# Opening of a hybrid encoder layer: the first chunk's projections behind its tiles, late rows behind the weights, and GpSimd casting keys and values

### Which function is being tuned?

```python
h = rmsnorm(x, norm_g)
q, k, v, ga, u, gb, mg = split(h @ w_in)
att = stick_breaking(q, k, v)            # 8 heads x 128, strictly causal, no softmax
pb = multi_scale_pool(u, buf, ...)       # trailing means of 2/4/8/16 frames minus self, x w_pool, x pool_scale
y_a = (att * silu(ga)) @ w_br_a
y_b = (pb * silu(gb)) @ w_br_b
m = sigmoid(mg[:D]) * y_a + sigmoid(mg[D:]) * y_b
x = rmsnorm(x + m @ w_out, final_g)
```

### What was edited?

- In the opening, rows 0 to 3 are loaded at once; rows 4 to 15 wait until the first weights have landed. There are 11 buffers for row tiles instead of 8. A chunk's projections of head 0 are placed directly behind its four tiles. For the first sequence ScalarE, not VectorE, copies the transposed tile into `hT`.
- The first pooling weights (slot 2) and `w_pool` are loaded among the first pairs of attention. The pooling halves of the first sequence come one head later.
- The stored pooling rows are loaded in the opening, to another place, and transposed behind the opening's projections, not at the start of the second sequence.
- VectorE writes keys and values once, to the float32 staging buffer; GpSimd casts them from there to `ktokb` and `vtok`, and a semaphore counts the casts. A staging buffer is written again only when its store and its cast are done.
- The next pooling weights are asked for behind the window sums on GpSimd, not ahead of them.

```diff
-NXS = 8
+NXS = 11
-HALVES = {0: [0], 1: [1], 2: [2], 3: [3], 4: [4], 5: [5], 6: [], 7: [6, 7]}
+HALVES = [{0: [], 1: [0], 2: [1], 3: [2], 4: [3], 5: [4], 6: [5], 7: [6, 7]},
+          {0: [0], 1: [1], 2: [2], 3: [3], 4: [4], 5: [5], 6: [], 7: [6, 7]}]
...
-    spt = nc.alloc_sbuf_tensor_at("spt", [16, D], F32, offset=(part_d + 31) // 32 * 32)
+    spt = nc.alloc_sbuf_tensor_at("spt", [16, D], F32, offset=gb_at + 8192)
...
-            add("kv_ev", s=s, h=h, tt=2 * t2, n=n, use=hold["use"])
-            ready[("v", s, h, t2)] = hold["use"]
-        return [("pe", 0.87, half(0)), ("pe", 0.87, half(1)), ("ev", 1.55, evac)]
+            add("kv_ev", s=s, h=h, tt=2 * t2, n=n, use=hold["use"], x=dict(kvb=kvb_at.get(n - 2, 0)))
+            ready[("v", s, h, t2)] = kvb_at[n] = tick("kvb") + 1
+        return [("pe", 0.87, half(0)), ("pe", 0.87, half(1)), ("ev", 0.7, evac)]
...
-                pieces = group("u", s, 0, u, tc, t0, wd, ("u", s, g, tc, j), last=end and j == 1, j=j, p=p)
+                pieces = group("u", s, 0, u, tc, t0, wd, ("u", s, g, tc, j), j=j, p=p)
...
                     add("pool", s=s, g=g, j=j, x=x)
+                    if end and j == 1:
+                        load_next(u.slot)
...
+        def first_pool_weights():
+            load_next(2)
+            plan[-1].x = dict(hn=count["norm"], use=PU[(s, 0)].last)
+            add("scales")
...
+                if s == 0 and hw == 0:
+                    ex.insert(5, [("bg", 0.0, first_pool_weights)])
...
-            for k in range(1, NXS - 1):
-                plan_xin(s, order[k], 0)
+            for k in range(1, NXS):
+                plan_xin(s, order[k], 0, 0 if k < 4 else 64)
+                if k == 3:
+                    add("sload")
             add("seq", s=s, x=dict(out=None))
+            first = 1 if s == LAST else 0
             gi = 0
+            def chunks_of(n):
+                return len(prj) if n >= NQ else 4 * n + n // 2
             plan_stats(s, order[0])
             for k in range(len(order)):
-                if k + NXS - 1 < len(order):
-                    plan_xin(s, order[k + NXS - 1], 0)
-                if k + 1 < len(order):
+                if k + 1 < len(order) and k != first + 3:
                     plan_stats(s, order[k + 1])
+                if k + NXS < len(order):
+                    plan_xin(s, order[k + NXS], 0)
                 plan_turn()
-                if k in (11, 14):
-                    load_next(2 if k == 11 else 1)
-                    plan[-1].x = dict(hn=k)
-                while gi < len(prj) and gi < (k - 3) * len(prj) / 16:
-                    run_pieces(prj[gi])
-                    gi += 1
-            add("scales")
+                if k == 12:
+                    load_next(1)
+                    plan[-1].x = dict(hn=k, use=None)
+                m = chunks_of((k + 1 - first) // 4)
+                for _ in range(4 if k == first + 3 else 1 if k % 4 != 2 else 2):
+                    if gi < m:
+                        run_pieces(prj[gi])
+                        gi += 1
+                if k == first + 3 and k + 1 < len(order):
+                    plan_stats(s, order[k + 1])
             while gi < len(prj):
                 run_pieces(prj[gi])
                 gi += 1
+            for half in range(2):
+                add("spool", half=half, use=pj_bank())
...
-        if s == LAST:
-            for half in range(2):
-                add("spool", half=half, use=pj_bank(), x=dict(hn=count["norm"]))
...
# TensorE, key transposes (kt) and attention's value matmuls
-                    w.wait_ge(free[x["src"].b], x["src"].k + 1)
+                    w.wait_ge(s_kvb, x["src"])
...
-                                u = ready[("v", s, h, kb // 2)]
-                                w.wait_ge(free[u.b], u.k + 1)
+                                w.wait_ge(s_kvb, ready[("v", s, h, kb // 2)])
...
# ScalarE
+                elif p.kind == "norm_ev" and p.s == 0:
+                    u = p.use
+                    w.wait_ge(full[u.b], u.f)
+                    e.activation(out=hT[:, :, p.tt * 128:p.tt * 128 + p.rows], in_=pst3(u.b)[:, :, 0:p.rows],
+                                 func=AF.Copy).then_inc(free[u.b], 1)
...
# VectorE
-                elif p.kind == "norm_ev":
+                elif p.kind == "norm_ev" and p.s > 0:
...
                     w.wait_ge(s_kv[sl], 32 * (p.n // 2))
+                    w.wait_ge(s_kvb, x["kvb"])
                     w.wait_ge(full[u.b], u.f)
-                    e.tensor_copy(out=kvst[sl][:, :, :, :].rearrange("p j t c -> p t j c"), in_=pv)
-                    e.tensor_copy(out=vtok[p.h % 2][:, p.tt:p.tt + 2, :], in_=pv[:, :, 1, :])
-                    e.tensor_copy(out=ktokb[:, p.tt % 8:p.tt % 8 + 2, :], in_=pv[:, :, 0, :]).then_inc(free[u.b], 1)
+                    e.tensor_copy(out=kvst[sl][:, :, :, :].rearrange("p j t c -> p t j c"), in_=pv).then_inc(free[u.b], 1)
...
# GpSimd
+                elif p.kind == "kv_ev":
+                    sl = p.n % 2
+                    w.wait_ge(free[p.use.b], p.use.k + 1)
+                    e.tensor_copy(out=ktokb[:, p.tt % 8:p.tt % 8 + 2, :], in_=kvst[sl][:, 0, :, :])
+                    e.tensor_copy(out=vtok[p.h % 2][:, p.tt:p.tt + 2, :], in_=kvst[sl][:, 1, :, :]).then_inc(s_kvb, 1)
...
# SyncE
-                elif p.kind == "spool" and p.half == 0:
-                    w.wait_ge(s_hn, x["hn"])
+                elif p.kind == "sload":
                     e.dma_start(out=spt[0:POOLBUF, :], in_=spool).then_inc(s_spt, 16)
...
                     w.wait_ge(s_hn, x["hn"])
+                    w.wait_ge(s_w[0], x["w0"])
                     src = xs[:, :] if p.tt == TT else xp[p.s, p.tt * 128:(p.tt + 1) * 128, :]
```

More of the change, by code:

```diff
@@ L298, in build_nc, with plan_xin @@
     x_read = [(0, 0)] * (NXS + NXL)
-    def plan_xin(s, tt, mt):
+    def plan_xin(s, tt, mt, w0=0):
         b = tick("xfirst") % NXS if s == 0 else NXS + tick("xlate") % NXL
@@ L304, in plan_xin @@
         xin_q.append(add("xin", s=s, tt=tt, n=b, rows=128 if tt < TT else DS,
-                         x=dict(fill=x_fill[b], mt=mt, sq=x_read[b][0], hn=x_read[b][1], pod=count.get("pout", 0))))
+                         x=dict(fill=x_fill[b], mt=mt, sq=x_read[b][0], hn=x_read[b][1], w0=w0, pod=count.get("pout", 0))))
     def plan_stats(s, tt):
@@ L337, in build_nc @@
     ready = {}
+    kvb_at = {}
     def group(kind, s, h, u, tc, t0, wd, key, last=False, j=0, **kw):
@@ L355, in evac @@
         def evac():
-            add(kind + "_ev", s=s, h=h, tc=tc, t0=t0, wd=wd, j=j, n=tick("kv") if kind == "skv" else 0, use=hold["use"], x=dict(kw))
+            n = tick("kv") if kind == "skv" else 0
+            add(kind + "_ev", s=s, h=h, tc=tc, t0=t0, wd=wd, j=j, n=n, use=hold["use"], x=dict(kw, kvb=kvb_at.get(n - 2, 0)))
             ready[key] = hold["use"]
@@ L432, in pool_groups, with pool @@
             for j in range(2):
-                pieces = group("u", s, 0, u, tc, t0, wd, ("u", s, g, tc, j), last=end and j == 1, j=j, p=p)
-                def pool(p=p, j=j):
+                pieces = group("u", s, 0, u, tc, t0, wd, ("u", s, g, tc, j), j=j, p=p)
+                def pool(p=p, j=j, end=end):
                     x = dict(p, u=ready[("u", s, g, p["tc"], j)], lev=count.get("lev", 0), nfix=count.get("fix", 0),
@@ L487, in lump @@
         silu_done[(s, h)] = tick("silu") + 1
-        for half in HALVES[h]:
+        for half in HALVES[min(s, 1)][h]:
             for f in gate_groups(s, half):
@@ L583, in head_extras @@
             gr = proj_groups(s, h + 1) if h + 1 < NH else []
-            bg = [pool_groups(s, half) for half in HALVES[h]]
+            bg = [pool_groups(s, half) for half in HALVES[min(s, 1)][h]]
             flat = []
@@ L859, in build_nc @@
         s_spt = sem("spt_in")
+        s_kvb = sem("kv_bf16")
         s_kv = [sem("kv%d_out" % i) for i in range(2)]
@@ L1344, in gpsimd @@
                         w.wait_ge(s_hn, x["hn"])
+                        if x["use"] is not None:
+                            w.wait_ge(full[x["use"].b], x["use"].f)
                     for j, (src, c0) in enumerate(p.u.src):
```

### What did one profiled run look like?

How to read it: one execution, slowest core, us unless ns; L and a number is a source line. 1 busy time by engine, 2 the same in 40 slices (tenths; PEclk the granted TensorE clock), 3 DMA queues, 4 the chain that set the end, 5 groups by cost and what they waited for, 6 DMA issues and landing times.

```text
span 2137.9 us, 37284 instructions; the slowest of 8 cores (2127.3 to 2137.9 us)
## 1 busy us (share of the span) xinstructions
PE 1913.0 (89%) x11572; PEld 1020.5 (48%) x11784; DVE 978.7 (46%) x1909; ACT 1177.5 (55%) x1809; POOL 607.1 (28%) x894
## 2 busy tenths in 40 slices
PE   3799999999997799998869999999999978899998
PEld 1455455555553344454535555555555533444443
DVE  3465554554552312355636545464655524212126
ACT  3167777777786633212247677676777857211124
POOL 1343333222202222321043534334233132233210
PEclk9899999999999999999989999999999999999999
DMA  7903413512514256659653655437366362244227
GB/s 171 124 26 46 62 33 46 68 32 41 72 39 60 22 123 114 89 117 202 210 60 49 78 64 65 56 52 85 54 73 80 59 76 28 23 40 40 21 72 264
DMA packets 327605, 162.06 MB, mean 76 GB/s; under 512 B 240572, under 2 KB 312252, under 8 KB 327416
## 3 DMA queue, kind: packets, MB, share of 16 engines
q0 software_dynamic: 238208, 63.45, 31.2%
q1 hardware_dynamic: 89208, 96.22, 15.1%
HBM read 171.77 MB, written 51.30 MB: 104 GB/s over the span
## 4 chain that ended last, share of the span: by engine, by line
PE 73%; issue 7%; DMA 6%; ACT 6%; DVE 5%; POOL 3%; SPq 1%; DVEq 0%; ACTq 0%; POOLq 0%; another core or an unknown queue 0%
PE psP L921 13%; PE psZ L1078 10%; PE psP L932 8%; PE psP L1078 8%; PE psP L961 5%; PE psZ L1031 5%; PE psZ L1002 5%; PE psO L1061 5%; PE psZ L1015 4%; PE psO L1078 3%; ACT SP L1151 2%; DMA y_p<-o 2%; DVE acc L1295 2%; DMA W<-w_in 2%; PE psZ L1090 1%
## 5 line engine op out<-in xcount | busy, mean ns | idle before, releaser
L1295 DVE TENSOR_TENSOR acc<-acc,SP 128x512 bf16<-128x512 bf16 (+3 forms) x584 | 259.6, 445 | 372.8 <-ACT SP L1151 338.8
L921 PE MATMUL psP<-hT,W 128*128 128x512 bf16 (+1 forms) x1749 | 387.6, 355 | 29.5 <-DMA W<-w_in 10.6
L1144 ACT ACTIVATE E<-psZ 128x1024 f32<-128x1024 f32 (+3 forms) x344 | 305.2, 887 | 140.3 <-PE psZ L1002 70.5
L1151 ACT ACTIVATE SP<-E 128x1024 bf16<-128x1024 f32 (+3 forms) x344 | 316.2, 919 | 0.2
L1157 ACT ACTIVATE AT<-psZ 128x512 bf16<-128x512 f32 (+2 forms) x344 | 188.3, 547 | 163.3 <-PE psZ L1031 146.0
L932 PE MATMUL psP<-W,hT 128*128 128x256 bf16 x2048 | 257.9, 273 | 5.3 <-DVE qT L1223 2.7
L1031 PE MATMUL psZ<-acc,negones 128*128 128x512 bf16 (+3 forms) x576 | 199.8, 347 | 56.4 <-DVE acc L1295 52.2
L921 PEld LDWEIGHTS psP<-hT,W 128*128 128x128 bf16 x1792 | 158.4, 98 | 188.7 <-issue 36.1
L1346 POOL DMA_DIRECT2D W<-w_in x128 | 113.9, 901 | 448.7 <-PE psP L921 261.3
L1015 PE MATMUL psZ<-SP,negtri 128*128 128x512 bf16 (+2 forms) x584 | 212.9, 370 | 16.1 <-ACT SP L1151 13.8
L932 PEld LDWEIGHTS psP<-W,hT 128*128 128x128 bf16 x2048 | 198.0, 98 | 60.3 <-issue 10.2
(11 more groups left out here) (157 smaller groups left out, 2665.4 us busy)
## 6 DMA issues: line engine op xcount, KB each, us to landing
W<-w_in POOLq DMA_DIRECT2D x128, 256.0 KB, 7.7
k_p<-kvst SPq DMA_DIRECT2D x128, 128.0 KB, 1.9
v_p<-kvst SPq DMA_DIRECT2D x128, 128.0 KB, 2.0
xt<-xp SPq DMA_DIRECT2D x32, 512.0 KB, 4.3
o<-xp SPq DMA_DIRECT2D x32, 512.0 KB, 6.1
y_p<-o SPq DMA_DIRECT2D x32, 512.0 KB, 5.9
xs<-xp SPq DMA_DIRECT2D x16, 512.0 KB, 13.6
cst<-ck POOLq DMA_DIRECT2D x32, 256.0 KB, 6.6
```

The lines of the kernel that those rows point to most:

```text
L921: ins = e.matmul(ps[u.b][:, 0:p.wd], lhsT=W[p.u.slot][:, kc, col, :], rhs=hT[:, kc, p.t0:p.t0 + p.wd], start=kc == 0, stop=kc == KC - 1)
L1144: e.activation(out=E[i % 2][0:K, a:b], in_=psZ[z.b // 2][0:K, a:b], func=AF.Exp).then_inc(s_e, 1)
L1151: e.activation(out=SPb[i % 2][0:K, a:b], in_=E[i % 2][0:K, a:b], func=AF.Ln, bias=1.0).then_inc(s_sp, 1)
L1295: e.tensor_tensor(out=un["out"][0:K, a0:a0 + n], in0=un["in"][0:K, a0:a0 + n], in1=sp[0:K, off:off + n], op=ALU.add).then_inc(s_acc, 1)
```

### How fast was the old version?

| | before |
|---|---|
| time, median of 3 runs | 2142.09 us (2138.77 to 2142.77) |
| profiled execution, its own time | 2139.57 us |
| span of its slowest core | 2137.9 us |
| TensorE busy (matmul) | 1913.0 us, 89% |
| ScalarE busy | 1177.5 us, 55% |
| VectorE busy | 978.7 us, 46% |
| GpSimd busy | 607.1 us, 28% |
| chain that ended last | TensorE 73%, issue 7%, DMA 6%, ScalarE 6%, VectorE 5%, GpSimd 3% |
| TensorE busy tenths in the first four of 40 slices | 3, 7, 9, 9 |

### What happened to the run time?

The kernel now needs 0.77% less time.

| | before | changed |
|---|---|---|
| median time | 2141.68 us (4 runs) | 2125.48 us (4 runs) |
| ratio, 95% interval | | 0.9923 (0.9906 to 0.9939) |
| span of the profiled execution's slowest core | 2137.9 us | 2123.9 us |
| VectorE, GpSimd, ScalarE busy | 978.7, 607.1, 1177.5 us | 893.4, 713.7, 1191.3 us |

The change makes the kernel faster by about 16 us, half of what was forecast. One execution of 2382.4 us, in a state that slows some executions of any kernel, is left out of the ratio.

What follows compares the result with a forecast made beforehand. TensorE, with 73% of the chain that ended last, was held by the opening, the second sequence's load and the casts: 2142 - 16 - 11 - 8 + 3 = 2110 us, 8 times in 10 between 2092 and 2129.

Steps and rivals of the forecast that it cites:

- VectorE's relief: Attention pairs: VectorE sheds two copies of keys and values; of TensorE's 52.2 us of waits for sums, 8 us go.
- The opening: Start of the kernel: weights ahead of rows 4 to 15, last chunk ends near 80 us; 16 us less.
- start near 27 us: Opening: head 0's projections begin near 27 us, not 38.36 us, with about two thirds of the bytes ahead of the weights.
- seven row tiles ahead of the weights: Old opening: TensorE waits 10.65 us for the first weights, which land behind seven row tiles.
- pace of 3.3 us: Opening: ScalarE paces each tile with a 1.05 us square, a copy estimated as long, and about 1.2 us of small steps.
- 73 us that it named: Opening: the twelve late row tiles end near 73 us, the last chunk near 80 us.
- The gate matmuls' move: Opening: the gate matmuls behind the projections, 9.43 us, move to the next head and save nothing.
- The stored rows' load: Second sequence: TensorE's single wait of 11.0 us for the pooling state's load goes once loaded in the opening; 11 us less.
- 3 us for key transposes: Casts on GpSimd: some key transposes wait for it behind its window sums, giving 3 us back.
- 106 us were counted: VectorE sheds two copies of 0.415 us, 128 times each, 106 us in all.
- The strongest way to the other side: GpSimd's casts come late, key transposes and evictions wait, opening stays bound by row tiles and stores: 2150 us; slower: 0.06.

### Why the direction and the range held and the size was half

The forecast was 2110 us, 32 us faster, with a range from 2092 to 2129 us; measured were 2125.48 us, 16 us faster. The main cause of the gain is the order of the loads: the first weights ahead of rows 4 to 15, and the stored pooling rows early. With rows 4 to 15 no longer waiting for the first weights, head 0's keys end at 98.2 us instead of 79.9 and the changed kernel took 0.9990 (0.9962 to 1.0018) of the time before instead of 0.9923, so that no gain was left clear of noise; with the stored rows' load put back to the second sequence it took 0.9982 (0.9970 to 0.9994). Half of the forecast is missing because VectorE's relief bought nothing among the attention pairs and because the loads of the pooling weights, behind GpSimd's window sums, cost 6 to 8 us that the forecast had no term for. The range held because it was wide: the measured time lies 3.5 us below its upper end.

- **The opening was to gain 16 us, with a start near 27 us and an end near 80 us: right.** In the medians of the cores the first projection starts at 24.7 us instead of 37.5 us and head 0's keys end at 79.9 us instead of 93.8 us, 13.9 us earlier. The forecast counted seven row tiles ahead of the weights in the old order; twelve were asked for by 25 us, and its start near 27 us came out all the same. Its pace of 3.3 us for each of twelve late tiles gives 39.6 us, which from 27 us ends at 66.6 us and not at the 73 us that it named; 6.4 us had no term. On the profiled core ScalarE gets the first late row at 31.02 us and ends the twelfth tile's copy at 72.9 us, 3.5 us for each. The copy takes 1.015 us (estimated 1.05), but ScalarE alone does not set this pace: it is busy 29.3 of these 41.9 us and waits the rest, mostly for TensorE's transposes. What ScalarE's copies into `hT`, the eleven buffers and the later pooling weights add was not run by itself.
- **What the forecast did not see: the parts of the opening stand in for one another.** From the first projection to the last keys the changed opening takes 55 us, the old one 56 us, and the old one with the casts alone on GpSimd 44 us (37.6 to 81.4 us): the casts alone gain 12.4 us there, as the traces read because VectorE gets the stores of keys and values out before the later weights (its waits of 10.4 us for stores are gone), and the new order gains 12.2 us without them (81.6 us with the casts put back). The two together gain 13.9 us, not the sum; the kernel that differs from the changed one only behind the opening ends its keys at 81.8 us, so differences of 2 us mean nothing here.
- **The gate matmuls' move was to save nothing: a little worse than that.** They had covered ScalarE's work in front of the first pair; without them TensorE waits 4.36 us for the first pair's softplus instead of 2.49 us.
- **The stored rows' load was to give 11 us: right.** With it put back, the stage from the first output tile to the second sequence's first pair is 10.2 us longer and TensorE waits 9.3 us for that load again on the profiled core.
- **VectorE's relief was to give 8 us among the pairs, against 3 us for key transposes that wait for GpSimd: this step failed.** TensorE's waits for the sums are 50.9 us after 52.2 us, though VectorE is busy 85 us less (106 us were counted, but copies in a row start 0.33 us apart). The copies had hardly stood in the way: of the 52 waits before, 3 (1.9 us together) have copies of keys and values in the unbroken run of VectorE's instructions ahead of the sum. In 33 of them (28.1 us) the instruction ahead is the product of the attention output with its gate, which itself waits for TensorE's value matmuls, and so it is in 33 of the changed kernel's 49 waits (27.8 us); 7 more (11.5 us, then 10.1 us) stand behind VectorE's pooling step. The key transposes wait 9.9 us for GpSimd, not 3. With the casts alone on GpSimd, all that comes behind the opening loses 4.6 us (-13.8 us at the first pair, -9.2 us at the end; 6.7 us are lost among the first sequence's pairs, about 4 us come back in the second). The casts were worth something in the opening alone.
- **A term was missing: the place of the pooling weights' loads.** The forecast gave it no price. Asked for behind GpSimd's window sums, they come too late for the next head's gate matmuls. With the loads alone put ahead of the sums again the ratio to the kernel before was 0.9887 (0.9868 to 0.9905) instead of 0.9923, some 7 us better, and the gates' wait for weights in the second sequence (6.7 us on the profiled core) was gone, while the pooling matmuls' wait for the sums rose from 15.4 to 19.1 us.

One such wait for a sum in the changed kernel: the softplus (L1178) is done at 106.44 us, but the sum `acc` (L1322) starts only at 108.6 us, behind the product (L1329) that waited for the value matmuls (L1083), and the matmul that reads the sum (L1054) waits 0.91 us.

```profile
105.92 0.52 ACT L1178 ACTIVATE SP<-E 128x384 bf16<-128x384 f32 x1
...
107.29 0.59 PE L1083 MATMUL psO<-AT,vtok 128*128 128x512 bf16 x2
...
107.99 0.69 DVE L1329 TENSOR_TENSOR GAT<-psO,GAT 128x512 bf16<-128x512 f32 x1 [3.34 <-PE psO L1083]
...
108.60 0.61 DVE L1322 TENSOR_TENSOR acc<-acc,SP 128x128 bf16<-128x128 bf16 x2
...
108.96 0.22 PE L1054 MATMUL psZ<-acc,negones 128*128 128x128 bf16 x1 [0.91 <-DVE acc L1322]
```

The sum by the medians of the cores: 13.9 us in the opening and 10.2 us for the stored rows make 24.1 us, of which 13.8 us are left at the end. Of the 10.3 us given back, the loads behind the sums are 6 to 8 us (6.0 by these medians, 7.7 by the ratios). The remaining 2 to 4 us lie among the first sequence's pairs. With the casts taken back to VectorE that stretch was 3.5 us shorter by the medians, so the casts are most of it as far as is known; what the later start of pooling by one head cost was not run by itself.

The strongest way to the other side, 2150 us, did not come: the key transposes wait 9.9 us in 20 waits, at most 2.0 us, and the staging buffers are free in time.

### What carries over to other kernels?

When weights and inputs race for the same DMA engines, decide which lands first, and lay the first matmuls directly behind the inputs that are let through; here the wait of the rows alone was worth little (0.9976 of the time before, keys 5.8 us earlier), and all the rest without it left the keys 4.4 us later than before. Two remedies for one stall do not add: ask what the stall would be with the other already in place. On an engine that works in order and also issues loads, price each load's place by the time from its issue to its first use (here 12.9 us on the way, 8 us of room), not by the engine's busy share.

### What did the runs show of the hardware that was not expected?

A cast on GpSimd (128x256, float32 to bf16, SBUF to SBUF) takes 0.40 us alone. It takes 1.31 or 1.32 us each of the six times that it starts beside VectorE's product of a row tile, whose inputs `xs` and `g_bc` both lie in SBUF, in the opening of the kernel with the casts alone. VectorE and GpSimd there, side by side:

```profile
47.49 1.27 DVE L1208 SCALAR_TENSOR_TENSOR hn<-xs,rsT,g_bc 128x1024 bf16<-128x1024 f32 x1
47.70 1.32 POOL L1386 CAST ktokb<-kvst 128x256 bf16<-128x256 f32 x1 [0.73 <-DVE kvst L1238]
48.68 0.68 DVE L1221 COPY hT<-psP 128x1024 bf16<-128x1024 bf16 x1
48.97 0.40 POOL L1387 CAST vtok<-kvst 128x256 bf16<-128x256 f32 x1
```

The first cast ends 0.26 us behind the product, and the one beside a copy out of PSUM is not slowed. The Trainium skill, "SBUF — State Buffer", section "Who interferes with whom", says that a VectorE instruction with two SBUF inputs contends with a GpSimd instruction that reads SBUF, and, of the ports that the two share, that whoever issues first holds them while the other blocks. The trace agrees.

Issuing a DMA from SyncE, mostly 0.4 us, took far longer where the DMA engines were busy: 2.7 to 4.7 us for three stores of the kernel before between 73 and 85 us, next to GpSimd's weight loads (DMA share 1.12 and 1.18 in the stretches from 70 to 90 us), and 2.2 to 3.9 us for four issues of the changed kernel between 33 and 46 us, behind eleven row tiles and with no weight load in flight (DMA share 0.98 and 0.94). The waiting buffer lost time already at the issue.

TensorE's granted clock in the changed opening falls to half, its lower level of 1.2 GHz, on the profiled core between 39 and 40 us (0.67 in that microsecond), behind a wait of 2.25 us for a normed row tile and within the next one, of 3.49 us, and is back at full at 53 us. On all eight cores the stretch from 40 to 45 us shows 0.50. The stretch from 40 to 50 us (columns: busy us of TensorE, its weight loads, VectorE, ScalarE and GpSimd, granted clock, DMA share, GB/s):

```profile
40.00:50.00 10.00, 4.77 (x23) 2.59 (x24) 3.85 (x3) 7.68 (x19) 0.00 (x0) 0.50 0.94 335
```
